# A new order of small visits in a recurrence turn, and token halves alternating between banks in the output projection

**Profile.** The page is one execution under the profiler, slowest core; times in us unless marked ns, Lnnn a source line. Parts: engine busy times, 40 slices in busy tenths (PEclk is TensorE's granted clock), DMA queues, the critical chain, the costliest instruction groups (busy, mean ns, idle before and its releaser), DMA issues. The chain is left out here.

```text
span 3109.8 us, 79318 instructions
## 1 busy us (share of the span) xinstructions
PE 2965.5 (95%) x33831; PEld 2750.2 (88%) x33831; DVE 1719.6 (55%) x2533; ACT 1071.7 (34%) x1802; POOL 402.5 (13%) x811
## 2 busy tenths in 40 slices
PE   5999999999997999999999999999999999997997
PEld 5998998988987899889899899899899898996997
DVE  4365545646545566566476575575575664665323
ACT  4332432433322234233243243243243242343332
POOL 2201001001003012012022021021021020110100
PEclk8999999999998999999999999999999999998998
DMA  3423424325333222222132122132132222222432
GB/s 103 113 69 121 127 61 149 104 55 175 92 103 98 60 68 71 57 71 66 49 82 61 52 76 71 43 85 68 47 82 54 63 71 60 68 70 79 156 89 94
DMA packets 368510, 255.32 MB, mean 82 GB/s; under 512 B 19380, under 2 KB 347568, under 8 KB 366256
## 3 DMA queue, kind: packets, MB, share of 16 engines
q1 hardware_dynamic: 342560, 184.18, 21.6%
q0 software_dynamic: 25600, 66.02, 6.7%
HBM read 212.69 MB, written 37.45 MB: 80 GB/s over the span
## 5 line engine op out<-in xcount | busy, mean ns | idle before, releaser
L204 PE MATMUL psum<-act_hi,w_hi 128*128 128x280 f32 (+2 forms) x5184 | 1585.7, 306 | 27.0 <-DVE w_lo L190 19.9
L206 PE MATMUL psum<-act_hi,w_lo 128*128 128x280 f32 (+2 forms) x5184 | 1513.8, 292 | 0.0
L205 PE MATMUL psum<-act_lo,w_hi 128*128 128x280 f32 (+2 forms) x5184 | 1512.2, 292 | 1.5 <-issue 1.5
L204 PEld LDWEIGHTS psum<-act_hi,w_hi 128*128 128x128 f32 (+1 forms) x5184 | 979.5, 189 | 91.1 <-issue 38.2
L205 PEld LDWEIGHTS psum<-act_lo,w_hi 128*128 128x128 f32 (+1 forms) x5184 | 979.3, 189 | 6.2 <-issue 2.7
L206 PEld LDWEIGHTS psum<-act_hi,w_lo 128*128 128x128 f32 (+1 forms) x5184 | 978.7, 189 | 0.0
L190 DVE TENSOR_TENSOR w_lo<-raw,w_hi 128x1024 fp32r<-128x1024 f32 (+1 forms) x324 | 396.2, 1223 | 260.9 <-ACT w_hi L182 252.1
L182 ACT CAST w_hi<-raw 128x1024 fp32r<-128x1024 f32 (+1 forms) x324 | 339.5, 1048 | 41.4 <-DMA raw<-in_w_out_dram 13.0
L1667 POOL DMA_DIRECT2D out_s_rwkv_dram<-arena x128 | 77.6, 614 | 1417.9 <-ACT arena L1815 1246.8
L2126 PE MATMUL psum<-arena 64*64 64x64 f32 x9984 | 211.2, 224 | 28.1 <-DVE arena L1954 15.2
L2126 PEld LDWEIGHTS psum<-arena 64*64 64x64 f32 x9984 | 185.3, 134 | 59.4 <-issue 59.1
(11 more groups left out here) (333 smaller groups left out, 3213.2 us busy)
## 6 DMA issues: line engine op xcount, KB each, us to landing
raw<-in_w_in_dram SPq DMA_DIRECT2D x288, 512.0 KB, 4.5
arena<-in_state_gla_dram POOLq DMA_DIRECT2D x32, 512.0 KB, 5.2
out_s_gla_dram<-arena POOLq DMA_DIRECT2D x32, 512.0 KB, 3.5
raw<-in_w_out_dram SPq DMA_DIRECT2D x32, 512.0 KB, 4.6
ob_dram<-arena POOLq DMA_DIRECT2D x16, 280.0 KB, 3.2
arena<-ob_dram POOLq DMA_DIRECT2D x16, 280.0 KB, 4.9
m_dram<-arena POOLq DMA_DIRECT2D x16, 280.0 KB, 2.6
act_lo<-m_dram SPq DMA_DIRECT2D x1, 4200.0 KB, 16.9
```

The costliest lines, as they stand in the source:

```text
L204: pe.matmul(out, hi, act_hi[:, k, cols], start=(k == 0), stop=False)
L205: pe.matmul(out, hi, act_lo[:, k, cols], start=False, stop=False)
L206: mm = pe.matmul(out, lo, act_hi[:, k, cols], start=False, stop=(k == KT - 1))
```

**Timings so far.**

| what | value |
| --- | --- |
| median of 3 runs | 3108.12 us (3104.93 to 3116.43) |
| profiled execution: its own time, its span | 3111.31 us, 3109.8 us |
| PE busy, weight loads busy | 2965.5 us (95%), 2750.2 us (88%) |
| DVE busy, ACT busy | 1719.6 us (55%), 1071.7 us (34%) |
| mean granted clock of PE | 0.983 |
| PE matmuls of the projections, all three kinds | 15552 |
| small matmuls of the recurrence by `each` (L2126) | 9984 |

**Task.**

```python
def _rwkv7_branch(zs, za, state, buf, mu, w0, w2, a0, a2, k_k, k_a, r_k, lnx_w, lnx_b):
    ...
    def step(S, inp):
        r_t, w_t, k_t, v_t, a_t, b_t = inp
        sa = jnp.einsum('nhvk,nhk->nhv', S, a_t)
        S = S * w_t[:, :, None, :] + sa[..., None] * b_t[:, :, None, :] + v_t[..., None] * k_t[:, :, None, :]
        return S, jnp.einsum('nhvk,nhk->nhv', S, r_t)
    ...

def _trunk(x, st_rwkv, st_shift, st_gla, gla_front, params):
    ...
        h = _rms_norm(x, norm_pre[l])
        z = h @ w_in[l]
    ...
        m = jax.nn.sigmoid(ga) * oa + jax.nn.sigmoid(gb) * ob
        x = x + _rms_norm(m @ w_out[l], norm_post[l])
```

**Change tried.** In a turn, the 2nd group of chunk products (`grams`) goes ahead of the transposes of v and takes banks 6 and 7, while the samples' states move from bank 6 to bank 5. The ninth chunk's transposes and products share one visit with the products after them. The ninth chunk of `b_k` is transposed on its own, earlier, into bank 4, and copied first. The products of the inverse are regrouped: one visit does three of them where two visits did, `run(2)` and `run(3)` between them become `run(4)`, and DVE's low part of tile 5 is taken in two halves between the copies. In the output projection, `two_halves` takes both token halves of a block one after the other in two banks, and successive tiles alternate between banks 0 and 1 and banks 2 and 3; the last tile takes its halves one after the other. ACT and DVE take the copies and the weight splits in another order there.

```diff
+            def two_halves(self, pe, t, banks, first, tokens, whole):
+
+                pe.wait_ge(self.lo.sem, self.lo.at(0, 2 * t + 2))
+                if t > 1:
+                    pe.wait_ge(self.evacuated.sem, self.evacuated.at(0, 2 * t - 2))
+                    pe.sem_inc(waited.sem, 1)
+                for n in range(2 * KT):
+                    half, k = (n // KT, n % KT) if whole else (n % 2, n // 2)
+                    cols = slice(first + half * tokens, first + (half + 1) * tokens)
+                    hi, lo = w_hi[t % 2][:, k, :], w_lo[t % 2][:, k, :]
+                    out = bank[banks[half]][:, 0:tokens]
+                    pe.matmul(out, hi, act_hi[:, k, cols], start=(k == 0), stop=False)
+                    pe.matmul(out, hi, act_lo[:, k, cols], start=False, stop=False)
+                    mm = pe.matmul(out, lo, act_hi[:, k, cols], start=False, stop=(k == KT - 1))
+                    if k == KT - 1:
+                        mm.then_inc(self.half.sem, 1)
+                    yield
...
@@ ACT, in a turn
-                    for g in range(3):
+                    for g, b, signal in ((2, 4, bk8_read), (0, 2, mine), (1, 3, bk_read)):
                         n = 8 if g < 2 else 2
-                        signal = bk_read if g == 2 else mine
-                        nc.scalar.copy(slots[:, 8 * g:8 * g + n, 0:C], bank[2 + g][:, 0:n * C].rearrange("p (s k) -> p s k", k=C)).then_inc(signal.sem, 1)
+                        nc.scalar.copy(slots[:, 8 * g:8 * g + n, 0:C], bank[b][:, 0:n * C].rearrange("p (s k) -> p s k", k=C)).then_inc(signal.sem, 1)
                         act.wait_ge(signal.sem, signal.next(i))
...
@@ DVE, in a turn
-                    pd.split_lo(dve, i, mine, 5)
...
+                    dve.wait_ge(inv_mm.sem, inv_mm.at(i, 1))
+                    both(lambda c, b: dve.tensor_copy(t2[:, c, :], b(4)), inv_b)
+                    pd.split_lo(dve, i, mine, 5, halves=(0,))
+                    dve.wait_ge(inv_mm.sem, inv_mm.at(i, 2))
+                    both(lambda c, b: dve.tensor_copy(t_d[:, c, :], b(4)), inv_b)
+                    grown(3)
+                    pd.split_lo(dve, i, mine, 5, halves=(1,))
+                    grown(5)
+                    grown(6)
...
@@ PE, in a turn
-                    grams(0, range(0, 4), 2)
+                    grams(0, range(0, 4), (2, 3))
+                    grams(1, range(4, 8), (6, 7))
                     turn_v(range(0, 4), bank[4])
                     pe.wait_ge(s8_ready.sem, s8_ready.at(i, 1))
-                    grams(1, range(4, 8), 6)
                     turn_v(range(4, 8), bank[5])
-                    run(7)
+                    run(9)
                     pe.wait_ge(gram_read.sem, gram_read.at(i, 1))
-                    grams(2, range(NF, NC), 2)
-                    pe.wait_ge(v_read.sem, v_read.at(i, 1))
-                    turn_v(range(NF, NC), bank[4])
-                    run(2)
-                    pe.wait_ge(v_read.sem, v_read.at(i, 3))
+                    turn_v(range(NF, NC), bank[3][:, P:2 * P])
+                    grams(2, range(NF, NC), (2, 3))
+                    pe.wait_ge(v_read.sem, v_read.at(i, 2))
...
                     each(6, of(t_d), of(n_d), crossed=(1, 0))
-                    run(2)
-                    pe.wait_ge(bk_read.sem, bk_read.at(i, 1))
+                    pe.wait_ge(bk8_read.sem, bk8_read.at(i, 1))
                     pe.wait_ge(af_ready.sem, af_ready.at(i, 1))
                     each(4, of(n_d), of(t_d), inv_mm, crossed=(1, 0))
-                    run(3)
+                    run(4)
                     pe.wait_ge(inv_a.sem, inv_a.at(i, 1))
                     pe.wait_ge(inv_b.sem, inv_b.at(i, 1))
+                    pe.wait_ge(bk_read.sem, bk_read.at(i, 1))
                     each(6, of(t2), of(x2), crossed=(0, 1))
-                    each(4, of(x2), of(t2), crossed=(0, 1))
-                    run(2)
+                    each(4, of(x2), of(t2), inv_mm, crossed=(0, 1))
                     each(2, of(t2), of(inv), inv_mm, crossed=(0, 1), keep=True)
-                    run(2)
+                    run(4)
                     pe.wait_ge(inv_a.sem, inv_a.at(i, 2))
+                    pe.wait_ge(inv_b.sem, inv_b.at(i, 2))
+                    each(6, of(n_d), of(t_d), inv_mm, crossed=(1, 0))
                     pe.wait_ge(inv_b.sem, inv_b.at(i, 3))
-                    each(6, of(n_d), of(t_d), crossed=(1, 0))
                     each(2, of(t_d), of(inv), inv_mm, crossed=(1, 0), keep=True)
                     run(4)
...
                     each(2, of(x2), of(inv), inv_mm, crossed=(0, 1), keep=True)
-                    run(3)
+                    run(4)
...
@@ ACT, output projection
+                pe_.split_hi(act, 0, a_order, 1)
                 for g in range(NPAIR):
-                    if g < NPAIR - 1:
-                        pe_.split_hi(act, 0, a_order, g + 1)
-                    if g:
-                        squares_of(g - 1, 1)
                     evacuate(g, 0)
+                    if g < NPAIR - 1:
+                        evacuate(g, 1)
+                    if g < NPAIR - 2:
+                        pe_.split_hi(act, 0, a_order, g + 2)
                     squares_of(g, 0)
-                    evacuate(g, 1)
-                squares_of(NPAIR - 1, 1)
+                    if g == NPAIR - 1:
+                        evacuate(g, 1)
+                    squares_of(g, 1)
...
@@ PE, output projection
                 for g in range(NPAIR):
-                    fill = pe_.steps(pe, 0, g, first=META, tokens=TOK // 2)
+                    last = g == NPAIR - 1
+                    fill = pe_.two_halves(pe, g, (g % 2 * 2, g % 2 * 2 + 1), META, TOK // 2, last)
                     for step in range(2 * KT):
-                        if g == 0 and step < KT:
-                            pe.wait_ge(m_lo.sem, step + 1)
+                        if g == 0 and step % 2 == 0:
+                            pe.wait_ge(m_lo.sem, step // 2 + 1)
                         next(fill)
-                        if g and step == 8:
-                            turned(g - 1, 1)
-                        if step == 26:
-                            if g == 0:
-                                pe.wait_ge(shift_ready.sem, 4)
-                                pe.sem_inc(waited.sem, 1)
+                        if g == 1 and step == 7:
+                            pe.wait_ge(shift_ready.sem, 4)
+                            pe.sem_inc(waited.sem, 1)
+                        if g and step in (7, 17):
+                            turned(g - 1, step == 17)
+                        if last and step == 26:
                             turned(g, 0)
```

More of the change, by code:

```diff
@@ L58 @@
 ZW = 1 + TP + NSEQ * (TS + 1)
-DV, DS, DG = 55, 11, 5
+DV, DS, DG = 55, 10, 5
 DED = 2
@@ L1440, in build @@
         gram_done, gram_read, v_turned, v_read = sig("d_gram_done", 3), sig("d_gram_read", 3), sig("d_v_turned", 3), sig("d_v_read", 3)
-        bk_turned, bk_read = sig("d_bk_turned", 1), sig("d_bk_read", 1)
+        bk_turned, bk8_read, bk_read = sig("d_bk_turned", 1), sig("d_bk8_read", 1), sig("d_bk_read", 1)
         s8_turned, s8_ready = sig("d_s8_turned", 1), sig("d_s8_ready", 1)
-        inv_mm, inv_a, inv_b, inv_ready = sig("d_inverse_products", 8), sig("d_inverse_scalar", 5), sig("d_inverse_vector", 9), sig("d_inverse_start", 1)
+        inv_mm, inv_a, inv_b, inv_ready = sig("d_inverse_products", 10), sig("d_inverse_scalar", 5), sig("d_inverse_vector", 9), sig("d_inverse_start", 1)
         t_done, a_rows_done, from_v_done = sig("d_t_done", 1), sig("d_a_rows_done", 1), sig("d_from_v_done", 1)
@@ L1508, in recount @@
             for s in (v_order, s_order, g_order, seeded, shifted, saved, low_read, k_squared, key_norm, cum_ready, exps, rk_ready,
-                      bonus_done, products, tanh_gate, decays_ready, a8_ready, gram_read, v_read, bk_read, s8_ready, inv_a, inv_b,
+                      bonus_done, products, tanh_gate, decays_ready, a8_ready, gram_read, v_read, bk8_read, bk_read, s8_ready, inv_a, inv_b,
                       inv_ready, af_read, af_ready, p_ready, q_ready, tail_ready, map_ready, gain_ready, r_ready, y_ready, s_ready,
@@ L1748, in turn_of @@
                     act.wait_ge(s8_turned.sem, s8_turned.at(i, 1))
-                    nc.scalar.copy(s8, bank[6].rearrange("p (s v) -> p s v", s=NSEQ)).then_inc(s8_ready.sem, 1)
+                    nc.scalar.copy(s8, bank[5].rearrange("p (s v) -> p s v", s=NSEQ)).then_inc(s8_ready.sem, 1)
                     act.wait_ge(s8_ready.sem, s8_ready.next(i))
@@ L1752, in turn_of @@
                         act.wait_ge(v_turned.sem, v_turned.at(i, g + 1))
-                        cs, src = (slice(4 * g, 4 * g + 4), bank[4 + g]) if g < 2 else (slice(NF, NC), bank[4][:, 0:P])
+                        cs, src = (slice(4 * g, 4 * g + 4), bank[4 + g]) if g < 2 else (slice(NF, NC), bank[3][:, P:2 * P])
+                        if g == 2:
```

(64 more changed lines are left out.)

**Estimate beforehand.** PE, busy 95% of the span, was taken to bound the kernel. From 3108 us, 35 us for the turns and 5 us for the output projection gave 3068; likeliest 3070 for some new short waits, range 3058 to 3090 us.

**After the run.** The edit saved 1.4% of the run time.

The changed kernel takes 3066.33 us (median of 4 runs, 3063.73 to 3070.77) against 3108.12 us measured before; the ratio is 0.9862 with a 95% interval of 0.9834 to 0.9889. A fourth run of the kernel before took 4231.11 us; it counts as slow and is left out of its median and of the ratio. The profiled execution took 3067.13 us, its span is 3065.6 us, 44.2 us less than before, and its mean granted clock is 0.982 against 0.983. DVE and ACT are as busy as before (1719.3 and 1071.5 us), and PE runs the same 33831 matmuls.

A forecast was written before the change was run, and what follows sets the result against it.

The forecast's parts named there:

- The long wait for DVE's update of the inverse: Recurrence turns: PE waits 15.2 us in 14 turns, about 1.1 us each; the new order should remove it.
- The short waits for copies: Recurrence turns, before the same small products: of 10.6 us unnamed waits 7 us go, plus 3 us too short for the list.
- Three merged visits: Recurrence turns: three of about fifteen visits per turn merge with a neighbour; 0.2 us times 3 times 16 is 10 us.
- The output projection: First tile's second half, about 6 us, hidden; 5.0 us wait for second tile's copy gone; late load stays; together about 5 us.
- its first term: Output projection, first tile: alternating halves hides its second half, 48 matmuls, about 6 us, which follows DVE's low parts.
- The way to a slower kernel: Output projection: 32 bank changes a tile cost PE 0.1 us each, 48 us over 15 tiles, 3116 us; slower by over 0.5%: 0.03.
- The sum of 35 us for the turns: Recurrence turns: the wait for the inverse's update, the short waits and the merged visits together save 35 us.

**Why the prediction was right, and where its terms were off.**

The forecast was 3070 us, in a range of 3058 to 3090; 3066.3 us were measured. The main cause is the one it gave first: PE, busy 95% of the span, no longer waits for the copies of DVE and ACT between the products of the matrix inverse. By the timeline these waits summed to 1.85 us in most turns and to 25.7 us from the second to the sixteenth, out of 41.9 us that the 16 turns gained.

- The long wait for DVE's update of the inverse (15.2 us in the list of PE's waits, counted as 15): right. With four steps of fill behind the products it is gone; with PE's old order in the inverse put back and DVE's new order kept, it returned as 17.0 us in all 16 turns, and the kernel took 3077.9 us instead of 3066.3. With DVE's new order alone in the old kernel it stayed at 16.9 us, and that kernel took 3097.5 us against 3108.2. So PE's order removes it.
- The short waits for copies (counted as 10 us, from 10.6 us of unnamed waits and some too short for the list): right in size, 0.30, 0.19 and 0.23 us a turn, 10.7 us from the second to the sixteenth, but the list was read wrongly. Its unnamed line held two things, short waits that recur in every turn and long idle stretches inside visits in a few turns ("breaks"); only the first went. The wait of 0.30 us went with the earlier copy of the ninth chunk: DVE's new order alone left it, and PE's old order did not bring it back. The other two went with DVE's new order alone.
- Three merged visits, a visit being a run of other matmuls between two stretches of fill, the projections' matmuls (counted as 0.2 us each, 10 us): under-sized. A turn went from 32 visits to 29, and not from about fifteen to twelve, but the sum used only the three. The two merged in the inverse are worth 0.60 us a turn where nothing breaks (14.92 against 14.32 us), and the new order of the gram products and v transposes with its merged visit 0.43 us. That is 16.5 us. Of the 0.43 us, 0.36 lie inside the first visit, where products of 64 rows and transposes of 128 rows no longer alternate: four transposes took 0.59 us when products followed, 0.42 us when the fill did. The rest, 0.19 us, is in the products, whose 31 in a row take 1.93 us and in two groups 2.12 us.
- Not foreseen: PE breaks off inside visits, where it waits for no semaphore. Distances of over 0.25 us between two starts inside a visit, where 0.02 is usual, and of over 0.40 inside the fill, where 0.13 is, come to 10.3 us in the 16 turns before (10 of them) and 14.1 us after (19). Cutting the longest visit in two brought them to 6.6 us, with no change in time that the runs separate. With PE's old order put back in the inverse they came to 0.4 us. Held against that kernel, two merged visits win 0.60 us a turn and the breaks take 0.83, so that the regrouping pays by its longer fills and not by its fewer visits. Held against the kernel before, more than half of the merge is kept, as that one lost 10.3 us to breaks with the same short visits. Why it lost more than the other two kernels with these visits (0.4 and 1.5 us) is open.
- The output projection (counted as 5 us): the sum came out at 4.6 us, partly by luck, as its first term was mis-sized. I said that alternating halves hides 6 us of the first tile behind DVE's low parts. The tile ended only 1.4 us earlier: its 96 matmuls need 12 us in any order, and in the kernel before the tile took 14.4 us from its first matmul to its last copy, so that little was there to win. A change of order can win back no more than the time in which PE had been held up. The wait of 5.0 us for the second tile's copy did go, and waits of 2.3 and 0.9 us for the late weights and for a copy stand in its place. With the old output projection put back the kernel took 3069.9 us and the last stretch 235.8 us instead of 230.1; as the same code took 234.7 us in the kernel before, the gain is known to about 1 us.
- The way to a slower kernel, 0.1 us for each change of bank: it did not come. The tiles of the output projection stay 12.64 us apart with 32 changes of bank in each.

The sum of 35 us for the turns was 7 us short, mainly because the visits' term was: 16.5 us instead of 10, of which about 4 us of additional breaks were lost again. A later estimate of mine, that the place of the low weight parts of the turn's tile 6 carried 0.84 us a turn, was wrong as well: with them put back the kernel took 3068.5 us, and a wait of only 0.25 us a turn came back. I had taken differences of medians of positions, into which the breaks of single turns had added up.

**What to carry to other kernels.**

On an engine that is busy 95% of the time, look at the starts instead of the idle list: the gap between the last fill matmul and the first one of a visit, against the gap of a visit that waits for nothing, shows waits of 0.2 us that a list by releaser calls issue or leaves out. Give a product as much fill behind it as the copies that the next product needs (here 1.7 us of DVE work against 0.8 us of fill left 1.1 us of wait in every turn), and do not count on merging beyond that: cutting a run of 124 tiny matmuls in two left the time as it was. Keep two products that write different halves of the partitions next to each other: together they took 1.01 us, taken apart 1.00 us each.

**What the runs showed of the hardware.**

- The breaks inside the visits of tiny matmuls belong to places in PE's stream: 13 of the 19 in the changed kernel stand at the very same matmul when only the output projection is put back, and 15 when only the low parts of tile 6 are. In one turn three of them are 127 matmuls apart twice (107 of the visit, 12 of the fill and 8; then 80, 12 and 35), which with their weight loads is 254 instructions, and 4.60 and 4.73 us apart in time. By the profile, the DMA queue of instructions moved 275 packets with 4.51 MB, 16.4 KB each. The Trainium skill, in "Runtime: NRT & Kernel Launch", section "Instruction fetch mechanics", says that an engine's instruction memory is refilled in blocks of 16 KiB or 256 instructions and that crossing a block is mostly hidden. The distances and the packet size agree; that the refill causes the breaks was not tested by itself. If it does, it is hidden in most places where matmuls stand 0.13 us apart (127 take 16 us), and not where 124 of them take 2.2 us; three breaks of 0.95 to 1.99 us, two in the kernel before and one in the changed one, do stand in the fill, each a few matmuls behind a visit.
- Changing the shape of the matmuls costs time: behind a visit of 64 x 64 products the second matmul of the fill starts 0.23 us after the first, and the later ones 0.13 us apart, and four transposes take 0.17 us more when products of 64 rows follow. The fill differs from the visit in its number type too, so the first figure is not the shape's alone for certain. The Trainium skill, in "TensorEngine Tiling (Array Packing)", section "Key Properties", states that a change of the tiling mode drains the engine. The rows agree in that the change costs time, and a visit cut in two between its transposes and its small products, which cost nothing, fits it.
- Two products with 64 output rows each, one for each head, written to different halves of the partitions, took as long as one: 1.01 us together against 1.00 us each alone.
- In the changed kernel, after 15.0 us of idle PE at the start of the output projection, its granted clock was 0.50 for the first 4 us, which is the lower level of 1.2 GHz, and its matmuls stood 0.23 us apart; from 2839.65 us on they stood 0.13 us apart.
